# First x tiles one by one into eight banks, rope tables of group 0 in place, and dense products that wait for each chunk of their operand

## The edit

Four things. (1) The eight transposed chunks of the first x get a bank each, and the statistics, the root and the scaling of that x are done tile by tile, with the transposes of a tile behind its scaling; the first two dense products of group 0 run over both tiles per chunk of their operand. (2) The rope tables of group 0 are computed in place, for 32 frequencies repeated four times, after the first h; their sines come behind the second root of group 0, and VectorE flips the sign of two quarters. (3) The tables of all groups, needed from group 1 on, are made after the first half of the first MLP product of group 0, stored to HBM and fetched as before. (4) Products over `merged`, `ff_h`, `o_ready` and the GLA outputs wait for each chunk of their operand ahead of the matmul that reads it. The ring `F` no longer holds the first eight tiles, so its later tiles fall on other banks.

```
@@ plan_psum
-        T.ring(('xt', 0, c), 'F', F)
+        T.tile(('xt', 0, c), c)
@@ TensorE
-            def proj(key, wv, col0, rhs, m=P):
+            def proj(key, wv, col0, rhs, m=P, chunk_ready=None):
                 claim(*key)
                 n = len(rhs)
                 for kc in range(n):
+                    if chunk_ready:
+                        pe.wait_ge(*chunk_ready(kc))
                     ins = e.matmul(T[key][0:m, :], wv[:, kc, col0:col0 + m], rhs[kc], start=(kc == 0), stop=(kc == n - 1))
...
+            def x_transposes_first():
+                for tt in range(4):
+                    pe.wait_ge(x_norm, tt + 1)
+                    for c in range(8):
+                        key = ('xt', 0, c)
+                        ins = e.transpose(T[key][:, tt * P:(tt + 1) * P], XA[:, tt, c * P:(c + 1) * P], IDENT)
+                        if tt == 3:
+                            ins.then_inc(T.fills(*key), 1)
...
                 if kind == 'my':
-                    pe.wait_ge(o_ready, 4 * g + 4)
+                    proj((kind, g, c), wW, c % 4 * 128, branch, chunk_ready=lambda k: (o_ready, 4 * g + k // 2 + 1))
                 else:
-                    for h in range(4):
-                        for dvc in range(2):
-                            pe.wait_ge(*T.done('go', g, h, dvc))
-                proj((kind, g, c), wW, c % 4 * 128, [AR[:, s, :] for s in range(20, 28)])
+                    proj((kind, g, c), wW, c % 4 * 128, branch, chunk_ready=lambda k: T.done('go', g, k // 2, k % 2))
...
-            x_transposes(0, range(8))
-            pe.wait_ge(setup, 1)
+            x_transposes_first()
...
-                pe.wait_ge(h_ready, h_count(g, 0, 7))
-                for i in range(2):
-                    proj(('c', g, i), wv, 256 + i * 128, rb)
+                if g == 0:
+                    proj_kc_major([('c', 0, 0), ('c', 0, 1)], wv, [256, 384], 0, 0)
+                    pe.wait_ge(setup, 1)
+                else:
+                    pe.wait_ge(h_ready, h_count(g, 0, 7))
+                    for i in range(2):
+                        proj(('c', g, i), wv, 256 + i * 128, rb)
...
-                    if hb == 0:
-                        pe.wait_ge(merged, 8 * g + 8)
...
-                        proj(('wo', g, c), wv, cl * 128, [AR[:, 28 + k, :] for k in range(8)])
+                        proj(('wo', g, c), wv, cl * 128, [AR[:, 28 + k, :] for k in range(8)], chunk_ready=lambda k: (merged, 8 * g + k + 1))
...
-                        if q == 0:
-                            pe.wait_ge(ff_h, 32 * g + 16 * hf + 16)
...
-                            proj(('f2', g, hf, c), wv, cl * 128, [AR[:, j, :] for j in range(16)])
+                            proj(('f2', g, hf, c), wv, cl * 128, [AR[:, j, :] for j in range(16)], chunk_ready=lambda j: (ff_h, 32 * g + 16 * hf + j + 1))
@@ ScalarE
+            def x_rstd_first(tt):
+                act.wait_ge(x_var, tt + 1)
+                n = act.step(e.activation(LST[:, tt, 14:15], LST[:, tt, 13:14], AF.Ln, bias=LN_EPS, scale=1.0))
+                act.wait_step(n)
+                e.activation(LST[:, tt, 14:15], LST[:, tt, 14:15], AF.Exp, scale=-0.5).then_inc(x_rstd, 1)
+            def rope_sines(k, sine, cosine):
+                act.wait_ge(angle, k + 1)
+                e.activation(sine, TMP[:, 5, :], AF.Sin).then_inc(sin_raw, 1)
+                act.wait_ge(absang, k + 1)
+                e.activation(cosine, TMP[:, 6, :], AF.Sin, bias=float(np.pi / 2), scale=-1.0).then_inc(cos_made, 1)
...
-            act.wait_ge(angle, 1)
-            e.activation(TMP[:, 4, :], TMP[:, 5, :], AF.Sin).then_inc(sin_raw, 1)
-            act.wait_ge(absang, 1)
-            e.activation(TMP[:, 0, :], TMP[:, 6, :], AF.Sin, bias=float(np.pi / 2), scale=-1.0).then_inc(rope_made, 1)
-            x_rstds(0)
             h_in_bf16(0)
...
                 rstd(('cstat', g), 256, rstd_ready, 1)
                 rstd(('qstat', g), 384, rstd_ready, 0)
+                if g == 0:
+                    rope_sines(0, TMP[:, 3, :], TMP[:, 2, :])
...
                     if hf == 0 and g + 1 < NG:
                         x_rstds(g + 1)
+                    if hf == 0 and g == 0:
+                        rope_sines(1, TMP[:, 4, :], XIN[:, 0, :])
@@ VectorE (rope_angles is the body of the old rope_tables up to the absolute angle)
+            def rope_sign():
+                dve.wait_ge(sin_raw, 1)
+                for q in (0, 2):
+                    n = dve.step(e.tensor_scalar(TMP[32 * q:32 * q + 32, 3, :], TMP[32 * q:32 * q + 32, 3, :], -1.0, None, ALU.mult))
+                dve.wait_step(n)
+            def rope_tables():
+                dve.wait_ge(e_kept, 1)
+                rope_angles(1)
+                dve.wait_ge(sin_raw, 2)
+                e.tensor_scalar(XIN[:, 1, :], TMP[:, 4, :], -1.0, None, ALU.mult).then_inc(rope_made, 1)
...
-            rope_tables()
             for tt in range(4):
                 x_stats(0, tt)
-            for tt in range(4):
-                x_normalise(0, tt)
+                if tt:
+                    x_normalise_first(tt - 1)
+            x_normalise_first(3)
...
             h_in_fp32(0)
+            rope_angles(0)
...
-                dve.wait_ge(rope_in, 128 * (g + 1))
+                if g:
+                    dve.wait_ge(rope_in, 128 * g)
+                else:
+                    dve.wait_ge(cos_made, 1)
+                    rope_sign()
...
                         if hf == 0 and j % 4 == 3 and g + 1 < NG:
                             x_stats(g + 1, j // 4)
+                        if hf == 0 and j == 15 and g == 0:
+                            rope_tables()
@@ SyncE: the stores of the tables move from the prologue into keep_rope(), called after the fetch of x for group 1;
@@ no fetch_rope(0)
```

More of the change, by code:

```diff
@@ L308, in build_program @@
         h_ready = sem("h_bf16_ready")
+        cos_made = sem("cos_made")
         angle, sin_raw, absang = sem("angle"), sem("sin_raw"), sem("abs_angle")
@@ L389, in proj, with proj_kc_major @@
                 for kc in range(n):
+                    if chunk_ready:
+                        pe.wait_ge(*chunk_ready(kc))
                     ins = e.matmul(T[key][0:m, :], wv[:, kc, col0:col0 + m], rhs[kc], start=(kc == 0), stop=(kc == n - 1))
                 ins.then_inc(T.fills(*key), 1)
-            def proj_kc_major(keys, wv, col0s, g):
+            def proj_kc_major(keys, wv, col0s, g, w):
                 for key in keys:
@@ L397, in proj_kc_major @@
                 for kc in range(8):
-                    pe.wait_ge(h_ready, h_count(g, 1, kc))
+                    pe.wait_ge(h_ready, h_count(g, w, kc))
                     for key, col0 in zip(keys, col0s):
@@ L457, in pe_program @@
             rb = [Rb[:, kc, :] for kc in range(8)]
-            x_transposes(0, range(8))
-            pe.wait_ge(setup, 1)
+            branch = [AR[:, 20 + k, :] for k in range(8)]
+            x_transposes_first()
             for g in range(NG):
@@ L673, in pe_program @@
                         if hf == 0 and q == 0:
-                            proj_kc_major([('f1', g, 0, 0, jl) for jl in range(4)], wv, [0, 128, 256, 384], g)
+                            proj_kc_major([('f1', g, 0, 0, jl) for jl in range(4)], wv, [0, 128, 256, 384], g, 1)
                         else:
@@ L835, in act_program @@
             e.dma_start(out=PV[:, :], in_=pv_d[:, :]).then_inc(pv_in, 16)
-            for q in range(4):
-                e.dma_start(out=POSB[32 * q:32 * q + 32, :], in_=pos_d[0:1, q * TG:(q + 1) * TG].partition_broadcast(32)).then_inc(pos_in, 16)
+            e.dma_start(out=POSB, in_=pos_d[0:1, 0:TG].partition_broadcast(P)).then_inc(pos_in, 16)
+            for tt in range(4):
+                x_rstd_first(tt)
             act.wait_ge(pv_in, 16)
-            act.wait_ge(angle, 1)
-            e.activation(TMP[:, 4, :], TMP[:, 5, :], AF.Sin).then_inc(sin_raw, 1)
-            act.wait_ge(absang, 1)
-            e.activation(TMP[:, 0, :], TMP[:, 6, :], AF.Sin, bias=float(np.pi / 2), scale=-1.0).then_inc(rope_made, 1)
-            x_rstds(0)
             h_in_bf16(0)
@@ L855, in act_program @@
                     act.wait_ge(ff_h, 32 * g)
-                else:
-                    act.wait_ge(rope_kept, 48)
                 rstd(('cstat', g), 256, rstd_ready, 1)
                 rstd(('qstat', g), 384, rstd_ready, 0)
+                if g == 0:
+                    rope_sines(0, TMP[:, 3, :], TMP[:, 2, :])
                 for h in range(0, 8, 2):
@@ L924, in x_stats @@
                 if g:
-                    dve.wait_ge(x_rstd, g)
+                    dve.wait_ge(x_rstd, g + 3)
                 dve.step(e.bn_stats(LST[:, tt, 0:6], XA[:, tt, 0:512]))
@@ L931, in x_normalise, with x_normalise_first @@
             def x_normalise(g, tt):
-                dve.wait_ge(x_rstd, g + 1)
+                dve.wait_ge(x_rstd, g + 4)
                 dve.wait_ge(x_var, 4 * g + 4)
```

(37 more changed lines are left out.)

## The program it belongs to

```
cos, sin = rope_tables(positions)        # ang = positions * inv_freq, 32 frequencies
h = layer_norm(x, ln_in_g, ln_in_b)
# token_mixer(h)
q_g, k_g, v_g, r_g, a_lr, q_lat, kv_lat, gate_logits = split(h @ w_in)
y_gla = (rms_norm(gla_chunked(...)) * silu(r_g)) @ w_o_gla
q = rms_norm(q_lat) @ w_q_b;   c_kv = rms_norm(kv_lat[:256])
q_rope, k_rope = apply_rope(...)         # [x1*cos - x2*sin, x2*cos + x1*sin]
y_mla = causal_attention(...) @ w_o_mla
mix = (g_gla * y_gla + g_mla * y_mla) @ w_out
h = layer_norm(alpha * h + mix)
h = layer_norm(alpha * h + square(relu(h @ w_ff1)) @ w_ff2)
```

## Baseline

| what | value |
|---|---|
| median of 3 runs (lowest to highest) | 1582.93 us (1579.62 to 1583.1) |
| the profiled execution's own time; its span | 1581.24 us; 1579.4 us |
| spans of the eight cores | 1570.9 to 1579.4 us |
| granted TensorE clock, mean of each core | 0.970 to 0.974 |
| PE busy, matmuls | 1394.0 us (88%), 6804 |
| DVE busy | 714.8 us (45%) |
| ACT busy | 778.1 us (49%) |
| POOL busy | 81.0 us (5%) |
| chain that ended last, by engine | PE 73%, ACT 10%, DVE 9%, issue 6%, DMA 1% |
| the line of `proj` (L390) in that chain | 49% |

### One profiled run, no edit

How to read it: one execution, slowest core, us unless ns; L and a number is a source line. 1 busy time by engine, 2 the same in 40 slices (tenths; PEclk the granted TensorE clock), 3 DMA queues, 4 the chain that set the end, 5 groups by cost and what they waited for, 6 DMA issues and landing times.

```text
span 1579.4 us, 21013 instructions; the slowest of 8 cores (1570.9 to 1579.4 us)
## 1 busy us (share of the span) xinstructions
PE 1394.0 (88%) x6804; PEld 595.2 (38%) x6804; DVE 714.8 (45%) x1140; ACT 778.1 (49%) x1224; POOL 81.0 (5%) x156
## 2 busy tenths in 40 slices
PE   2969988999989987998999998799899999988995
PEld 1324433444323443444422344344442234433442
DVE  6544554442653445533444344643354233545234
ACT  2337666133466673413356668341336657756033
POOL 0000000000000000000000000000000000000000
PEclk9989999999999999999999999999999999999998
DMA  7616758897743758788572375978857117565871
GB/s 172 116 32 110 131 94 167 135 153 153 129 122 70 126 103 155 141 154 165 82 151 54 57 134 104 171 129 153 168 83 143 29 37 127 111 119 96 151 135 54
DMA packets 38283, 186.25 MB, mean 118 GB/s; under 512 B 4753, under 2 KB 4881, under 8 KB 21282
## 3 DMA queue, kind: packets, MB, share of 16 engines
q0 software_dynamic: 21888, 152.18, 57.3%
q1 hardware_dynamic: 15954, 32.42, 6.8%
q10 hardware_dynamic: 336, 0.30, 0.1%
HBM read 321.60 MB, written 15.47 MB: 213 GB/s over the span
## 4 chain that ended last, share of the span: by engine, by line
PE 73%; ACT 10%; DVE 9%; issue 6%; DMA 1%; DVEq 0%; ACTq 0%; POOLq 0%
PE psb L390 49%; PE psb L551 4%; PE psb L598 3%; PE psb L520 3%; PE psb L400 2%; PE psb L523 2%; ACT Sbf L790 1%; ACT AR L874 1%; PE psb L562 1%; DVE Sst L1018 1%; PE psb L532 1%; DVE xin L970 1%; ACT R L833 1%; DMA ws<-wstream 1%; PE psb L449 1%
## 5 line engine op out<-in xcount | busy, mean ns | idle before, releaser
L390 PE MATMUL psb<-Rb,ws 128*128 128x512 bf16 x2176 | 501.3, 384 | 23.3 <-ACT TMP L736 10.2
L390 PE MATMUL psb<-AR,ws 128*128 128x512 bf16 x2048 | 465.4, 382 | 29.5 <-DVE R L1232 10.2
L390 PEld LDWEIGHTS psb<-Rb,ws 128*128 128x128 bf16 x2176 | 210.5, 99 | 290.5 <-issue 59.5
L390 PEld LDWEIGHTS psb<-AR,ws 128*128 128x128 bf16 x2048 | 199.1, 98 | 284.0 <-issue 54.4
L874 ACT ACTIVATE AR<-psb 128x1024 bf16<-128x1024 f32 (+3 forms) x160 | 141.8, 895 | 95.7 <-PE psb L523 94.7
L901 ACT ACTIVATE TMP<-psb 128x512 f32<-128x512 f32 x128 | 73.6, 595 | 222.0 <-PE psb L390 218.2
L1249 POOL DMA_DIRECT2D ws<-wstream x152 | 80.8, 532 | 1446.7 <-PE psb L390 1292.9
L1218 DVE TENSOR_TENSOR AR<-TMP 128x512 bf16<-128x512 f32 x128 | 86.0, 689 | 112.9 <-ACT TMP L901 112.6
L819 ACT ACTIVATE AR<-R 128x512 bf16<-128x512 f32 x64 | 40.4, 631 | 159.2 <-DVE R L1232 80.4
L551 PE MATMUL psb<-AR,V 128*128 128x512 bf16 (+3 forms) x320 | 87.8, 357 | 31.9 <-DVE AR L1152 13.3
L520 PE MATMUL psb<-AR,KT 128*128 128x512 bf16 (+3 forms) x320 | 87.8, 357 | 3.3 <-DVE TMP L1140 3.2
(11 more groups left out here) (142 smaller groups left out, 1406.1 us busy)
## 6 DMA issues: line engine op xcount, KB each, us to landing
ws<-wstream POOLq DMA_DIRECT2D x132, 1024.0 KB, 9.7
AR<-x SPq DMA_DIRECT2D x16, 512.0 KB, 13.0
out<-TMP SPq DMA_DIRECT2D x32, 256.0 KB, 4.0
ws<-wstream POOLq DMA_DIRECT2D x8, 768.0 KB, 8.4
R<-h_spill SPq DMA_DIRECT2D x24, 256.0 KB, 4.9
ws<-wstream POOLq DMA_DIRECT2D x8, 512.0 KB, 5.1
ws<-wstream POOLq DMA_DIRECT2D x4, 800.0 KB, 9.4
h_spill<-TMP SPq DMA_DIRECT2D x12, 256.0 KB, 7.4
```

The costliest lines, as they stand in the source:

```text
L390: ins = e.matmul(T[key][0:m, :], wv[:, kc, col0:col0 + m], rhs[kc], start=(kc == 0), stop=(kc == n - 1))
```

## Measured

The edit saved 0.92% of the run time.

The changed kernel takes 1566.82 us in the median of four runs, the kernel before 1581.28 us in the same comparison: a ratio of 0.9908, 95% interval 0.9881 to 0.9935, or 14.5 us less. Runs in which the four cores of a die were granted a lower clock and took longer (one of these four, 1707.3 us; the others took 1565.4 to 1567.9) count in no ratio of this document. The profiled execution took 1565.76 us; the spans of its cores are 1555.5 to 1563.9 us, mean granted clocks 0.965 to 0.968 (0.970 to 0.974 before).

A forecast was written before the change was run, and what follows sets the result against it. TensorE, busy 88% of the span, was taken to set the time, so its waits count. Start -12.5, chunk waits -16 and later rope tables with table load and banks +7 gave -21.5 us: 1561 us, range 1553 to 1570.

The forecast's parts named there:

- waits per chunk -16: TensorE's 9.0 us on squared hidden chunks vanish, merged-chunk waits shrink about 1.5 us per group, attention operand gives 1: -16.
- rope tables of the later groups and the rest +7: Groups 1 to 3: tables made on VectorE cost +4.5 us, a table load and shifted banks +2.5.
- Net -12.5: Start of group 0: 15 us gained by earlier first products, some 2.5 given back by the in-place rope.
- about 25 instead of 40.3: Start: first two products end at 24 us, the next follow at about 25 instead of 40.3, gaining 15 us.
- a landing at 26.7 us: Start: second weight block (800 KB) takes 13.4 us, to about 26.7, while 768 KB of rope tables are stored beside it.
- some 2.5: In-place rope of group 0 gives back some 2.5 us: late sines, two table loads, two sign flips before the key rope.
- +4.5: VectorE makes later tables after group 0's last hidden chunk; two 3.46 us products fill both banks, the third waits: +4.5 us.
- A table load at the start of group 1: An added table load at group 1's start, put together with shifted banks at +2.5 us.
- Shifted banks: Later tiles falling on other banks, put together with the table load of group 1 at +2.5 us.
- The strongest way to slower: Rope passes and new bank order stall TensorE in every group, denser TensorE gets less clock: 1588 us; slower given 0.01.

The follow-up runs named there:

- the seventh kernel: Changed kernel whose first two weight blocks of group 0 are not fetched; GpSimd fills their buffers with the constant 0.03: 1562.83 us, ratio 0.9891.

## Review

### Why the prediction was nearly right, and where it failed

The forecast was 1561 us (1553 to 1570), -21.5 us; measured were 1566.8 and -14.5. Direction and range held. Its sum was: start -12.5, waits per chunk -16, rope tables of the later groups and the rest +7. The waits came out as forecast; the three other parts together were put at -5.5 us and brought 2 us or nothing.

**Main cause of the gain: the waits per chunk.** The forecast gave them 16 us, read from two rows of TensorE's waits (9.0 us for the last squared hidden chunk, 7.7 us for the last merged chunk) and 1 us for the attention operand. The kernel before with these waits alone took 1565.66 us against 1581.3, ratio 0.9906 (0.9891 to 0.9921): 15.6 us, all of what the whole change brings. With these waits alone undone the changed kernel took 1579.63 us, 0.9987 (0.9976 to 0.9998) of before. The step was right and well sized: 15 hidden chunks are 3.2 us of work against a wait of 1.8 us, so that wait went whole; seven merged chunks are 1.5 us against 1.9, and 0.3 us stayed each time; and the stages behind them kept the gain, 1.4 to 2.3 us each and 3.9 in the last, which holds two such waits.

**The step that failed: "Net -12.5" for the start.** Taken up to the first MLP product of group 0, on the mean of eight cores, the start is worth 9.6 us (changed kernel against the kernel with the chunk waits alone) or 8.4 (changed kernel with the chunk waits undone, against the kernel before). The forecast had the third product at "about 25 instead of 40.3", 15 us gained. On the mean core it starts at 29.15 us instead of 41.49, 12.3 us earlier. What holds it is the landing of the second weight block: on six of the eight cores TensorE waits for it, up to 1.9 us, and starts the third product 0.24 us after it; on the other two (cores 2 and 7) the first products, at a low clock, outlast the landing by 0.5 and 0.7 us. The forecast had read a landing at 26.7 us with the stores of the rope tables beside it and put the product ahead of that, as if the block would come sooner without them. It did not on the four cores whose loads come early (landing 11.8 to 13.4 us after issue, 12.0 to 13.4 before the change), and came about 1 us sooner on the four late ones (15.1 to 16.2, before 16.6 to 16.7). Besides, all this was read off core 7 alone, one of the early four in the execution before the change. The early cores gained 13.8 us at the third product, the late ones 10.9; on core 7, late in the changed kernel's execution, the first weights landed at 24.9, the first product began at 25.44 and the third at 31.69, against 24.69 on core 3. With the first two weight blocks made on the chip the kernel took 1562.83 us, 2.7 us less by the ratios, which the intervals do not resolve, and the first product still began at 20.9 to 25.5 us: constants and x are late on those cores as well. So the late loads are shown in the traces, but what they cost the end is only bounded.

**Given back at the start: "some 2.5".** From the third product to the first GLA value product the mean core loses 3.5 us again. TensorE waits 1.0 us for the key rope and 0.8 us (0.2 before) for the rank-16 gate copy behind it; a table load is among the rest, and in the attention of group 0 the time at the lower clock level is 18.5 us against 15.8 before (17.5 with the chunk waits alone). The clock shows at the first products too: on the four late cores they ran at a granted clock of 0.56 to 0.70, on the early ones at 1.00. TensorE of core 7 idled 5.66 us for its weights, and the 16 matmuls after it took 6.41 us at 0.56, while on core 3, idle for 2.0 us, they took 3.61 at 1.00.

```profile
25.44:31.85 6.41, 6.41 (x17) 2.31 (x18) 4.99 (x10) 0.12 (x1) 0.00 (x0) 0.56 1.00 150
```

(core 7 of the changed kernel: length, busy times, granted clock 0.56, DMA share, GB/s.) The Trainium skill, TensorE: Matmul & The Clock Gate, section HAM oscillation — how this bites in real kernels, says that a wait for data between bursts of matmuls lets the array's clock drop to half, so that the next burst starts slow; this trace agrees. The length of the wait alone does not decide it here: with the first weights made on the chip all eight cores waited 1.9 to 2.0 us before these 16 matmuls, and four of them ran at 0.68, four at 1.00. Nor did the slow clock cost much at this place, as the second block landed only at 31.0 us on core 7.

**Rope tables of the later groups: "+4.5".** The stall was called rightly, mechanism and size: 4.1 us, because VectorE did the passes before it emptied the two banks. What was missed hangs on it. The waiting saved in that same stage (1.8 us) is swallowed by the stall: with whole-operand waits it was 2.2 us, with waits per chunk 4.1. And the clock fell behind it: 12.7 us at the lower level in that stage against 6.1 with the chunk waits alone, about 3 us. From the first MLP product of group 0 to the first value product of group 1 the changed kernel is 8.3 us longer than the one with the chunk waits alone (+6.0 against -2.3), where 4.5 for the stall and a part of 2.5 for a table load had been put; behind that stage another 2.3 us are lost. Where both kernels wait for whole operands the two figures are 5.8 and 0.8, so the forecast's +7 holds without the chunk waits and is some 3.6 us short with them. With the same passes spread over five gaps of VectorE the stage became 6.2 us shorter and the kernel ran at 0.9872 (0.9853 to 0.9892) of before, 1560 us.

**"A table load at the start of group 1".** It came, behind the last square (start, duration, engine; core 7 of the changed kernel), and TensorE waited 1.60 us for the latents:

```profile
397.17 0.60 ACT L870 ACTIVATE AR<-psb 128x512 bf16<-128x512 f32 x1 [1.13 <-PE psb L393]
397.78 1.28 ACT L712 ACT_TABLE_LOAD   x1
...
399.08 0.60 ACT L712 ACTIVATE TMP<-psb 128x512 f32<-128x512 f32 x1
...
401.47 3.71 PE L393 MATMUL psb<-Rb,ws 128*128 128x512 bf16 x16 [1.60 <-DVE AR L1142]
```

In the kernel before, core 7, it was 0.18 us:

```profile
401.44 3.71 PE L390 MATMUL psb<-Rb,ws 128*128 128x512 bf16 x16 [0.18 <-DVE AR L1104]
```

The Trainium skill, ScalarE: Activation LUTs, section What ACT_TABLE_LOAD costs, gives 1283 ns for the load, which the trace shows, and some 1380 ns of draining beside it, which the trace does not: the logarithm starts 0.02 us after the load ends, and the load 0.01 us after the square before it.

**Shifted banks.** Put with the table load at +2.5. With every later tile back in its old bank the changed kernel took 1567.12 us, ratio 0.9902 (0.9884 to 0.9920) against 0.9908: the order of banks is worth nothing that shows in the sum, about 2 us lost in group 1 and regained in group 2.

**The strongest way to slower** was that a denser TensorE is granted less clock. The clock did fall, 70.8 to 87.8 us at the lower level, which is at most 8.5 us of work. But with the chunk waits alone, where TensorE loses the same waits, the level stands at 74.7, so density can account for at most 4 of the 17 us. Of the 17, 6.2 stand in the stage with the stall, 2.3 in that of the first products and 2.7 in the attention of group 0. Another 7.1 fall between the value products and the MLP of group 1; neither the spread passes nor the old banks took more than 2 of these away, undoing the chunk waits took 4, and why the clock falls there stays open.

### What to carry to other kernels

A wait for the whole operand in front of a long in-order product is worth its row in the table of waits, as far as the chunks already there hold work for it; that is the cheapest part of such a change and here all of its gain. A gain at the start must be read from an early and from a late core, with the landing of every transfer that the earlier start will ask for; a landing is not to be put sooner because another transfer leaves, without a trace that shows it. Work moved off the prologue needs a gap of its engine: in one block ahead of the adds that free a two-bank ring it cost 4.1 us of stall and some 3 us of clock behind it; in pieces between them there was no stall, and the stage was 2.1 us longer than without the passes, 1.4 of them for the table load.

### What the runs showed of the hardware that was not expected

Loads at the start come in two kinds: with eight cores loading at once, the same 1 MB took 7.5 to 8.1 us on four cores and 10.2 to 11.3 us on the other four, in all six kernels that fetch it. Which cores are late changes from execution to execution, but it was always one of each pair 0 and 1, 2 and 3, 4 and 5, 6 and 7 (in the seventh kernel, by the landing of x, too). Why one core of a pair is served first no run shows. Taking 768 KB of table stores out of that stretch did not quicken the second block on the early cores (11.8 to 13.4 us after, 12.0 to 13.4 before) and by about 1 us on the late ones. TensorE's granted clock was 0.56 in the 6.4 us after an idle 5.66 us; after idle stretches of 1.9 to 2.0 us it was 0.68 on some cores and full on others. Semaphore waits between consecutive matmuls left no gap that the timeline shows: the first two tiles of the second MLP product of group 0, 32 matmuls with 16 waits among them, took 7.07 us, 0.22 us each, as elsewhere.
